# First layer's shift and scale blocks streamed on TensorE, with the first two input projections taken k slice by k slice

**Trace summary.** How to read it: one execution, slowest core, us unless ns; L and a number is a source line. 1 busy time by engine, 2 the same in 40 slices (tenths; PEclk the granted TensorE clock), 3 DMA queues, 4 the chain that set the end, 5 groups by cost and what they waited for, 6 DMA issues and landing times.

```text
span 1960.9 us, 21485 instructions
## 1 busy us (share of the span) xinstructions
PE 1827.9 (93%) x8590; PEld 1383.0 (71%) x8590; DVE 962.3 (49%) x1865; ACT 602.3 (31%) x880; POOL 302.7 (15%) x200
## 2 busy tenths in 40 slices
PE   7998889999989999979999999999989978999998
PEld 6465657554436676757788788576688656989998
DVE  5555422573251656557666766426115253446453
ACT  3400101222253542343212322320014345446362
POOL 0036100021013011003100320014001013102030
PEclk8999988899998999989999999999879988999999
DMA  7220112201210133414444444220221220344553
GB/s 291 107 84 23 43 65 102 97 35 66 81 48 27 49 145 122 147 65 150 148 153 150 153 166 153 69 105 28 82 107 63 75 104 28 133 174 151 177 189 108
DMA packets 34050, 208.94 MB, mean 107 GB/s; under 512 B 3808, under 2 KB 5216, under 8 KB 10528
## 3 DMA queue, kind: packets, MB, share of 16 engines
q1 hardware_dynamic: 33952, 207.58, 30.2%
HBM read 206.52 MB, written 1.05 MB: 106 GB/s over the span
## 4 chain that ended last, share of the span: by engine, by line
PE 68%; issue 12%; DVE 8%; POOL 7%; ACT 3%; DMA 2%; SPq 0%; POOLq 0%; ACTq 0%; DVEq 0%
PE ps L438 25%; PE ps L810 5%; PE ps L811 5%; PE ps L812 5%; PE ps L468 4%; PE ps L615 3%; POOL SG L1922 3%; PE ps L453 3%; PE ps L455 2%; POOL arena L1899 2%; PE ps L454 2%; PE ps L645 2%; PE ps L566 2%; PE ps L684 2%; DVE arena L1489 1%
## 5 line engine op out<-in xcount | busy, mean ns | idle before, releaser
L438 PE MATMUL ps<-H,ring 128*128 128x512 f32 (+2 forms) x1344 | 501.6, 531 | 13.5 <-ACT H L969 7.2
L438 PEld LDWEIGHTS ps<-H,ring 128*128 128x128 f32 (+1 forms) x1344 | 259.0, 196 | 235.5 <-issue 218.4
L810 PE MATMUL ps<-parts 128*128 128x512 f32 (+1 forms) x1024 | 349.7, 341 | 16.8 <-DVE parts L1322 16.8
L811 PE MATMUL ps<-parts 128*128 128x512 f32 (+1 forms) x1024 | 346.9, 339 | 0.0
L812 PE MATMUL ps<-parts 128*128 128x512 f32 (+1 forms) x1024 | 346.8, 339 | 0.0
L1383 DVE SCALAR_TENSOR_TENSOR SQ<-ring,cs,SQ 128x256 f32<-128x256 f32 x616 | 253.8, 488 | 0.0
L1357 DVE TENSOR_TENSOR parts<-ring,parts 128x1024 fp32r<-128x1024 f32 x128 | 151.1, 1222 | 155.7 <-ACT parts L1009 155.7
L810 PEld LDWEIGHTS ps<-parts 128*128 128x128 f32 x1024 | 196.6, 192 | 37.7 <-issue 18.2
L1009 ACT ACTIVATE parts<-ring 128x1024 fp32r<-128x1024 f32 x128 | 128.4, 1050 | 280.2 <-PE ps L812 272.1
L812 PEld LDWEIGHTS ps<-parts 128*128 128x128 f32 x1024 | 196.5, 192 | 20.6
L811 PEld LDWEIGHTS ps<-parts 128*128 128x128 f32 x1024 | 196.8, 192 | 19.8 <-issue 0.2
(11 more groups left out here) (217 smaller groups left out, 2171.5 us busy)
## 6 DMA issues: line engine op xcount, KB each, us to landing
ring<-in_w_ff SPq DMA_DIRECT2D x64, 1024.0 KB, 4.8
ring<-in_w_in SPq DMA_DIRECT2D x60, 1024.0 KB, 4.9
ring<-in_w_mod SPq DMA_DIRECT2D x48, 1024.0 KB, 4.8
ring<-in_w_branch SPq DMA_DIRECT2D x32, 256.0 KB, 5.3
ring<-in_w_out SPq DMA_DIRECT2D x8, 1024.0 KB, 6.1
arena<-in_tables_rt SPq DMA_DIRECT2D x2, 1280.0 KB, 5.5
X<-in_x SPq DMA_DIRECT2D x1, 2048.0 KB, 12.7
ring<-in_w_in SPq DMA_DIRECT2D x2, 640.0 KB, 4.9
```

The costliest lines, as they stand in the source:

```text
L438: last = pe.matmul(ps[row0:row0 + m, 0:n], w[:, k, cols:cols + m], rhs[:, k, 0:n], start=(k == 0), stop=(k == kt - 1))
L810: pe.matmul(ps[:, 0:nt], w_hi[:, k, c], x_hi[:, k, 0:nt], start=(k == 0), stop=False)
L811: pe.matmul(ps[:, 0:nt], w_hi[:, k, c], x_lo[:, k, 0:nt], start=False, stop=False)
```

**Old kernel.**

- median of three runs: 1963.65 us (1954.56, 1963.65, 1980.62)
- span of the profiled execution: 1960.9 us
- TensorE matmul busy: 1827.9 us, 93% of the span
- VectorE busy: 962.3 us, 49%
- ScalarE busy: 602.3 us, 31%
- chain that ended last: TensorE 68%, issue 12%, VectorE 8%, GpSimd 7%, ScalarE 3%, DMA 2%

**Computes.**

```python
def modulate(x, g, shift, scale):
    return rms_norm(x, g) * (1 + scale) + shift
...
    for l in range(DEPTH):
        need_ctx = l < DEPTH - 1
        mod = jax.nn.silu(c) @ w_mod[l] + b_mod[l]
        mod_ctx = jax.nn.silu(c_ctx) @ w_mod[l] + b_mod[l]
        sh1, sc1, g1, sh2, sc2, g2 = jnp.split(mod[:, None, :], 6, axis=-1)
        csh1, csc1, cg1, csh2, csc2, cg2 = jnp.split(mod_ctx, 6, axis=-1)
        o_lat, o_ctx = hybrid_mixer(
            modulate(x, norm1_g[l], sh1, sc1), modulate(x_ctx, norm1_g[l], csh1, csc1),
            w_in[l], ...)
```

**Change tried.** The eight shift and scale blocks leave the ring. They are loaded in four pairs (a shift block and the scale block of the same features) into the arena, which is free at that time, between the other first loads. TensorE takes them as the moving operand: the stationary operand is `wide`, the two conditions padded with zeros to 32 columns, and the k slices go round four column groups of 32, so that four partial sums land in four groups of 32 partitions of one bank. ScalarE copies the bank to SBUF, and TensorE turns rows to columns and adds the four groups by a product with the selecting table `sel`. VectorE then adds the bias and makes the coefficients of two k slices. `H` is normed in the same pairs of slices, and hff and hfb are computed with k outside: each k slice of `H` goes through the four tiles' banks in turn, and after each slice the rows or the columns of the next pair are done. The later first-layer modulation blocks keep VectorE's sums. The bf16 masks are loaded last, with a semaphore of their own.

```diff
     for l in range(DEPTH):
-        plan += [("mod", l, b) for b in range(8)] if l == 0 else []
         for n in ("hff", "hfb", "hq", "hv", "hg", "mq", "mk", "mv", "mo", "mg", "rq", "rk", "rv", "rg"):
             plan += [("in", l, n)] + extra(l, "in", n)
...
-DIRECT = MODS[1:8:2]
-SUMMED = [key for key in MODS if key not in DIRECT]
+SUMMED = MODS
+
+FIRST = 4
+FIRST_TILES = [(name, j) for name in ("hff", "hfb") for j in range(2)]
...
+        wide = sb("wide", KD * 32)[:, :].rearrange("p (k c) -> p k c", k=KD)
...
+        def first_block(i):
+            return unit(4 * i, 4).rearrange("p (k c) -> p k c", k=KD)
...
             def modulation(key):
-                n = SUMMED.index(key) if key in SUMMED else None
...
+                n = SUMMED.index(key)
...
+            def first_rows(i):
+
+                pe.wait_ge(*s_sil.at("wide"))
+                ps = bank(("mrow", i), fixed=-2 + i % 2)
+                for x in range(2):
+                    w = first_block(2 * i + x)
+                    pe.wait_ge(s_first[2 * i + x].sem, 16)
+                    for k in range(KD):
+                        c = 32 * (k % 4)
+                        last = pe.matmul(ps[c:c + 32, 256 * x:256 * x + 256], wide[:, k, :], w[:, k, :],
+                                         start=(k < 4), stop=(k >= 4))
+                last.then_inc(*product.up(("mrow", i)))
+
+            def first_columns(i):
+
+                pe.wait_ge(*s_row.at(("row", i)))
+                ps = bank(("mcol", i), fixed=1)
+                for x in range(2):
+                    for j in range(2):
+                        a = 256 * x + j * P
+                        last = pe.matmul(ps[:, 4 * x + 2 * j:4 * x + 2 * j + 2], SQ[:, i % 2, a:a + P], tab("sel"),
+                                         start=True, stop=True)
+                last.then_inc(*product.up(("mcol", i)))
+
+            def first_products():
+
+                banks_of = [bank((name, 0, j)) for name, j in FIRST_TILES]
+                first_columns(0)
+                for k in range(KD):
+                    pe.wait_ge(*s_h.at(("h", 0, 0, k)))
+                    for (name, j), ps in zip(FIRST_TILES, banks_of):
+                        w = weights(pe, ("in", 0, name))[:, 0:2048].rearrange("p (k c) -> p k c", k=KD)
+                        last = pe.matmul(ps[:, :], w[:, k, j * P:(j + 1) * P], H[:, k, :], start=(k == 0), stop=(k == KD - 1))
+                        if k == KD - 1:
+                            last.then_inc(*product.up((name, 0, j)))
+                            new_last[("in", 0, name)] = (name, 0, j)
+                    if k // 2 + 1 < FIRST:
+                        (first_columns if k % 2 else first_rows)(k // 2 + 1)
...
-                for key in (MODS[1], MODS[0]) if l == 0 else []:
-                    modulation(key)
+                if l == 0:
+                    first_rows(0)
                 for k in range(KD) if l == 0 else [KD - 1]:
                     norm_sum(l, 0, k)
-                for i in (3, 2, 5, 4, 7, 6) if l == 0 else []:
-                    modulation(MODS[i])
+                if l == 0:
+                    first_products()
                 before = []
                 for name in ("hff", "hfb", "hq", "hv"):
                     for j in range(4 if name == "hv" else 2):
-                        proj(l, name, j)
+                        if l or (name, j) not in FIRST_TILES:
+                            proj(l, name, j)
...
-            for n in range(2):
-                load(n)
             sp.dma_start(X, io["x"]).then_inc(s_input.sem, 16)
-            sp.dma_start(tb[:, :], io["tables16"]).then_inc(s_input.sem, 16)
...
+            load_first(0)
+            load(0)
+            load(1)
+            load_first(1)
+            load_first(2)
+            load(2)
+            load_first(3)
+            sp.dma_start(tb[:, :], io["tables16"]).then_inc(s_masks.sem, 16)
+            for n in range(3, len(plan)):
                 load(n)
...
                     last.then_inc(*s_h.up(("h", l, w, k)))
+                    if l == 0 and w == 0 and k % 2 == 0 and k // 2 + 1 < FIRST:
+                        first_rows(k // 2 + 1)
+
+            def first_rows(i):
+
+                ps = read(act, ("mrow", i))
+                freed(("mrow", i), "first_modulation_rows", ("row", i))
+                if i >= 2:
+                    act.wait_ge(*product.at(("mcol", i - 2)))
+                act.activation(SQ[:, i % 2, :], ps[:, :], ACT.Copy).then_inc(*s_row.up(("row", i)))
...
+            act.activation(wide[:, :, 0:2], csv[:, 0], ACT.Silu).then_inc(*s_sil.up("wide"))
...
-                    mod_sums(MODS[0])
-                    for i in range(2, 8, 2):
-                        mod_sums(MODS[i])
-                        modulation(MODS[i - 1])
-                        modulation(MODS[i - 2])
-                    modulation(MODS[7])
-                    modulation(MODS[6])
-                    dve.wait_ge(s_input.sem, 32)
+                    dve.wait_ge(s_input.sem, 16)
+                    first_modulation(0)
                 dve.wait_ge(*s_sq.at(("rt", l, w)))
                 for k in range(KD):
+                    if l == 0 and w == 0 and k and k % 2 == 0:
+                        first_modulation(k // 2)
```

More of the change, by code:

```diff
@@ L162 @@
 for _n, _w in (("ident", 128), ("ones", 128), ("blk", 128), ("upto", 128), ("from", 128), ("rotm", 128),
-               ("rotr", 128), ("eps", 1)):
+               ("rotr", 128), ("eps", 1), ("sel", 2)):
     TF[_n] = (_at, _at + _w)
@@ L307, in build @@
         s_input = signal("input_loaded")
+        s_masks = signal("masks_loaded")
+        s_first = [signal(f"first_modulation_loaded{i}") for i in range(2 * FIRST)]
+        s_row = signal("first_modulation_rows")
         s_rtab = signal("retention_tables_loaded")
@@ L435, in dense @@
                 for k in range(kt):
-                    if name[0] == "hff" and name[2] == 0:
+                    if name[0] == "hff" and name[1] and name[2] == 0:
                         pe.wait_ge(*s_h.at(("h", name[1], 0, k)))
@@ L483, in modulation @@
             def modulation(key):
-                n = SUMMED.index(key) if key in SUMMED else None
[L486 to L492, removed]
+                n = SUMMED.index(key)
+                for s in range(2):
+                    pe.wait_ge(*s_macc.at((key, KD - 1, s)))
                 ps = bank(key)
@@ L495, in modulation @@
                     a = slice(j * P, (j + 1) * P)
[L496 to L500, removed]
                     for s in range(2):
@@ L905, in load @@
                     user = {"mod": s_macc, "ff1": s_wlo, "ff2": s_wlo, "out": s_ml}.get(before[0], product)
-                    user = product if before in DIRECT else user
                     sp.wait_ge(*user.at(last))
@@ L914, in _, with load_first @@
             sp.dma_start(tf[:, :], io["tables"]).then_inc(s_const.sem, 16)
-            for n in range(2):
-                load(n)
             sp.dma_start(X, io["x"]).then_inc(s_input.sem, 16)
-            sp.dma_start(tb[:, :], io["tables16"]).then_inc(s_input.sem, 16)
-            layer = len(plan) // DEPTH
-            for n in range(2, len(plan)):
+            def load_first(i):
+                for x in range(2):
+                    a = (i + FIRST * x) * 2048
+                    sp.dma_start(unit(4 * (2 * i + x), 4), io["w_mod"][0, :, a:a + 2048]).then_inc(s_first[2 * i + x].sem, 16)
+            load_first(0)
[7 more added lines that the diff above has]
+            for n in range(3, len(plan)):
                 load(n)
@@ L942, in square @@
                 if l == 0 and w == 0 and k == 0:
-                    act.wait_ge(s_input.sem, 32)
+                    act.wait_ge(s_input.sem, 16)
                 if l > 0 or w > 0:
@@ L956, in norm @@
                         split_high(l, 0)
+                if l == 0 and w == 0:
+                    first_rows(0)
                 ps = read(act, ("ss", l, w))
@@ L1240, in _ @@
             act.activation(csv[:, 1], csv[:, 0], ACT.Silu).then_inc(*s_sil.up("silu"))
+            act.wait_ge(*s_mod.at("zero"))
+            act.activation(wide[:, :, 0:2], csv[:, 0], ACT.Silu).then_inc(*s_sil.up("wide"))
             act.wait_ge(*s_mod.at("lbdiff"))
@@ L1386, in mod_sums, with first_modulation @@
                 new_last[key] = (key, KD - 1, 1)
+            def first_modulation(i):
+                ps = read(dve, ("mcol", i))
+                freed(("mcol", i), "modulation", ("first", i, 1))
+                for x in range(2):
+                    a = 8 * x + 2 * i
+                    dve.tensor_tensor(modv[:, 0, a:a + 2, :], ps[:, 4 * x:4 * x + 4].rearrange("p (m s) -> p m s", s=2),
+                                      prm(0, "bmod")[:, a:a + 2].unsqueeze(2).broadcast_to([P, 2, 2]), ALU.add)\
+                        .then_inc(*s_mod.up(("first", i, x)))
+                dve.wait_ge(*s_mod.at(("first", i, 1)))
+                k = slice(2 * i, 2 * i + 2)
```

(12 more changed lines are left out.)

**Forecast.** The prediction took TensorE to bound everything after the first 97 us, so hq's shift passes to the end: sweep ending near 83, hq starting near 87, about 4 us later, gave 1968 us, range 1953 to 1986.

**Effect.** The kernel needs nearly the same time, 0.46% more.

The changed kernel takes 1971.6 us (median of 20 runs) against 1961.88 us of the kernel before: a ratio of 1.0046, 95% interval 1.0026 to 1.0065; the ratio is taken over the fast runs, and one of the 20, 1994.58 us, was slow and is left out of it. That is some 9 us more, a small but real loss. The profiled execution has a span of 1971.1 us.

What follows compares the result with a forecast made beforehand.

Steps and rivals of the forecast that it cites:

- the direction and the mechanism: Whole kernel: waits between slices and for hq's load start hq near 87, about 4 us later; 1968 us.
- the transfers no longer set the end: First loads: at 359 GB/s the first pair lands near 17 us, hfb near 37, the last pair near 43.
- the column groups overlap: 16 narrow matmuls after an even slice: an estimate of 2 us if the four column groups overlap, 7 if not.
- the sweep's waits eat the earlier start: hff and hfb: TensorE waits between slices, a pair costs about 13.6 us, the end near 83 is no earlier.
- the forecast 39: Start of the sweep: the first slice with hfb's two tiles ends near 39 us.
- the forecast 44: Sweep behind the first slice: three pairs of about 13.6 us and the last 6.9, ending near 83.
- a kernel near 1954 us: Faster case: copy and coefficient steps hide better, groups overlap fully, the sweep ends near 70 us.
- hq then waits for its weights: Behind the sweep: hq's load, issued behind block 9's, takes some 6 us, 1.7 hidden; hq starts near 87.

**Why the prediction was right, and where it was too low.**

**The main cause.** The change lost some 9 us (ratio 1.0046) because hff and hfb were computed with k outside, each slice of H going through all four tiles before the next, in turn with the making of the next slices' coefficients. The waits between the slices gave away the 19.4 us that the streaming of the modulation blocks had won, and the next projection, hq, then stood still for its weights: its end came 8.70 us later than before. With the streaming kept and k inside, tile by tile as before, the kernel was faster than before: ratio 0.9962 (0.9943 to 0.9981), median 1951.16 us. The prediction had the direction and the mechanism; it sized the loss at 4 us. That 1968 us lies within 3.6 us of the measured 1971.6 is in part luck: it was counted from 1963.65 us, and the kernel before takes 1961.88 over 20 runs.

**That the transfers no longer set the end: right.** In the changed kernel the first product starts at 32.13 us instead of 51.57, and TensorE waits for modulation blocks only twice, both times for the first pair.

**That the column groups overlap: right.** The prediction took 2 us for the rows of a pair if the groups overlap and 7 if not. The trace has 32 instructions in 1.91 us at full clock, where 32 full-width ones of the same 256 moving columns take 6.96 (64 hv instructions in 13.92): 3.6 times as fast. The Trainium skill, "TensorE: Matmul & The Clock Gate", Part 3, says that matmuls in different column groups run at the same time, and gives 2.38 times for three groups; the trace agrees in kind, with 3.6 for four groups in float32.

**That the sweep's waits eat the earlier start: right, and shown.** A pair of slices was put at 13.6 us and took 13.94 (from 47.76 to 61.70); the sweep's end was put near 83 and came at 82.76. That it came so close is two small errors against each other: the first slice ended 1.5 us before the forecast 39 (at 37.52), and the rest took 1.2 us more than the forecast 44. TensorE waited 15.5 us for slices of H, in seven waits: 3.87 before the first slice, then 1.51 after each even slice (ScalarE's copy stands before the next slice's shift) and 2.38 after each odd one (columns, coefficients, norm, shift in a row). With the same rows and columns moved one slice ahead there was no wait between slices, and the sweep ended at 68.97. For a sweep that ends near 70 the prediction had named a kernel near 1954 us. That sweep came, the time did not: the ratio was 0.9992 (0.9960 to 1.0024), where 1954 would be 0.995. hq still waited 5.14 us for its weights and ran 1.8 us longer at the lowered clock.

**That hq then waits for its weights: right, a little too small, and for one more reason.** The forecast was that hff's slot comes free only at the end of the sweep and that hq's load stands in the queue behind the load of block 9, the modulation block that takes that slot. Block 9's load left at 81.08 us instead of 68.22, hq's at 81.68, and it landed 6.6 us later; hq started at 88.30, where the forecast had 87. What the prediction left out is hq's own slot: it was that of block 8, an earlier modulation block, which VectorE sums only after the last slice's norm, and these sums ended at 81.66, after hff's slot was free. So both slots came free at the end of the sweep, and no run frees one of them alone. With hq's weights loaded early into a place of their own the loss was gone: ratio 1.0002 (0.9985 to 1.0020).

**The term that was missing: the clock behind the wait.** The sum let hq take its usual time once started. It took 16.95 us instead of 13.84: behind a wait of 4.75 us the granted clock was 0.50, the lower of its two levels (1.2 of 2.4 GHz), from 88.30 to 94 us, and 1.00 from 97 on. With six matmuls that nobody reads put into the wait hq took 13.73 us at a granted clock of 1.00. The Trainium skill's page "TensorE: Matmul & The Clock Gate", Part 1, says that the clock halves when TensorE idles and comes back once it has been busy; the rows agree, 1.00 up to the wait, 0.50 behind it and 1.00 again. The forecast put hq's start 4.3 us later (87 against 82.71); the 3.1 us of slow clock and the 1.3 us of a later start make up the rest of the 8.70 us by which hv starts later, and the time is some 9 us longer.

**What to carry to other kernels.**

An early start is worth only what the order behind it keeps: when data come in pieces, put the making of the next piece at least one step ahead of its use in every engine's order, or do all pieces first and let the long products run without gaps. Turning k outside keeps every block's weights busy to the end, so ask which load stands behind those slots, and ask it of the load's own slot too: a load that is issued in order goes only when every slot before it and its own are free. To a wait of TensorE of several microseconds add the slow clock of the work behind it, which is no fixed sum: 3.1 us behind a wait of 4.75 here, 1.8 behind one of 5.14 with the coefficients made a slice ahead.

**What the hardware showed that was not expected.**

The same sweep, with the same waits of 1.5 and 2.4 us between its products, ran at full clock in one trace (granted clock 1.00 from 39.5 to 82.7 us, 3.70 us for a later slice's eight matmul instructions, 7.13 for the last sixteen) and partly at the lower level in another (5.40, 6.68 and 10.19 us for 8, 8 and 16 instructions, at a mean granted clock of 0.69, 0.55 and 0.70). That cost 7.7 us, of which 5.5 are left in the sweep's end (88.27 instead of 82.76), since this sweep had begun 1.9 us earlier. A third trace, with hq's weights loaded early, has one such stretch (8.83 us for the last sixteen). All four slow stretches of later slices stand behind a wait of 2.4 us, of nine such waits in the three traces; behind the nine waits of 1.5 us every slice took 3.70 us. So the same code loses clock in one execution and not in the next. That the waits are the cause fits these rows and the sweep without them (1.00 from 44 to 69 us), but was not tested by itself.
